# Hybrid decoder layer on eight cores: two gate SiLUs moved ahead of the first normalised chunk, transposes moved one gate product later

## The chip, the cores and the metric

The kernel runs on the 8 NeuronCores of one Trainium2 chip. Each core works alone on half a sequence: 4 sequences, two halves each, 1,024 tokens of its own on every core and 1,040 tokens ahead of them. The metric is the device time of the slowest core, in microseconds. TensorE (PE) multiplies matrices into eight banks of PSUM, ScalarE (ACT) applies functions, VectorE (DVE) does elementwise work and scans, GpSimd (POOL) and SyncE (SP) issue transfers (POOL also casts). The engines run side by side, each takes its own instructions in the order in which they are written, and they wait for one another only through semaphores.

## What is computed

One layer, with tokens as rows and width 2,048:

```python
z = rms_norm(h) @ w_in + b_in              # 5 blocks of 1024 columns
xc = causal_conv4(z_x);  y_lru = rg_lru(xc) * silu(z_g)
v  = z_a * sigmoid(z_b)                    # GLU
v  = causal_conv31(v);   v = silu(layer_norm(v))
y_conf = (v @ pw_w + pw_b) * silu(z_gc)    # z_gc: the gate of the convolution branch
out = h + rms_norm(concat(y_lru, y_conf) @ w_out)
```

## The kernel before

Weights and activations are bf16, sums are fp32. Channels lie on the partitions in most stages, in 8 blocks of 128. The program of every engine is an order written out by hand. Its stages on TensorE are: transposes of the normalised input together with the GLU products; then eight rounds `j` over the recurrent branch, each with the width-31 convolution of a part of the other branch; then the stage that is changed here; then the pointwise product (16 products of 8 matmuls, L603) and the output projection (512 matmuls, L612).

The changed stage begins with 16 **gate products** `m` = 0 to 15, called gc in the code. Each is 16 matmuls of 512 columns (L339, tile `win`) into bank `GC_BANK[m % 4]`. ScalarE empties that bank with `silu_gc(m)` (L805, into `yc`, semaphore `a_gc`). From `m` = 4 on a product waits until the bank is free, that is until `silu_gc(m - 4)` is done.

Between the products lies the layer norm. The convolution's output sits in `C` with 16 channels times 8 token phases on the partitions. Its sums over channels come from `stats()` (L504) after product 3. VectorE makes mean and variance, ScalarE makes `RSTD` from them with Ln and Exp (L816, L818). Then the 64 columns of `C` are handled in 8 **chunks** `a` of 8: VectorE subtracts the mean (`centre`, L1145) and multiplies by `RSTD` (`norm`, L1152), and ScalarE applies `silu_s(a)`, 8 SiLUs (L823, into `sprime`). TensorE turns each chunk round twice: `turn_tokens(a)`, 8 transposes of `sprime` (L551) into bank 6 or 7, which VectorE copies to `tt` (`evac_t1`, L1171); then `turn_channels(a)`, 8 transposes of `tt` (L563) into bank 3 or 4, which VectorE copies to `st` (`evac_t2`, L1176). VectorE's copies stand behind all its `centre` and `norm` work. The pointwise product reads all of `st`. Behind its last copy VectorE has the end of the last recurrence (`inject`, `scan_p`, `scan_o`, `y_lru`, 8 instructions), and only then the evacuation of the pointwise products (L1194, semaphore `v_pw`), for which the pointwise products from the ninth on wait.

GpSimd issues the loads of the output weights (`load_wout`, L1240) into buffers that the gate products and the chunks leave free. It waits for the products' semaphore `t_gc` and for that of `turn_tokens`, `t_t1`.

Of the kernel before, what the change touches and what calls it, by code (L numbers as in the profile page):

```python
# [21 lines left out]
PT = [(0, 348), (348, 346), (694, 346)]  # L22
OT = [(0, 512), (512, 512)]
GC_BANK = [0, 1, 2, 5]
PW_BANK = [3, 4, 6, 7, 0, 1, 2, 5]
NT = 17
HALO = 6

# [64 lines left out]
def slot_free(S, n):  # L93

    if n < 0:
        return {-3: (S.a_ub, u_n(7, 1)), -2: (S.v_v, u_n(7, 1)), -1: (S.a_ub, u_n(7, 0))}[n]
    j, i = n // 7, n % 7
    if i < 3:
        return S.v_xp, 3 * j + i + 1
    if i < 5:  # L100
        return S.a_g, 2 * j + i - 2
    return S.v_xo, 2 * j + i - 4


def win_q(kind, j):

    return {"ub": 2 * j, "ua": 2 * j + 1, "x": 16 + 2 * j, "g": 17 + 2 * j, "gc": 32 + j}[kind]
# [30 lines left out]
def build_program():  # L138
# [39 lines left out]
    with stack:  # L178
        S = Sems()
# [96 lines left out]
        def vcol(nm, j=0, n=1):  # L276
            return vecs[:, VC[nm] + j:VC[nm] + j + n]
# [42 lines left out]
        def _(e):  # L320
# [13 lines left out]
            def win_wait(q):  # L334
                e.wait_ge(d_win[win_slot(q)], 16 * win_turn(q))

            def proj(q, out, rhs, k0=0, k1=KT):
                for k in range(k0, k1):
                    ins = e.matmul(out, lhsT=WIN[win_slot(q)][:, k, :], rhs=rhs(k), start=(k == 0), stop=(k == KT - 1))  # L339
                return ins  # L340
# [113 lines left out]
            def conv4(own, j, t):  # L454
                t0, n = (OT if own else PT)[t]
                o = TP + t0 if own else t0
                sem, v = chain_free(S, "cv", own, j, t)
                e.wait_ge(sem, v)
                if own:
                    e.wait_ge(S.v_xo, 2 * j + 2)  # L460
                else:
                    e.wait_ge(S.v_xp, 3 * j + t + 1)
                    if t == 2:
                        e.wait_ge(S.v_xfix, j + 1)
                b = PSB[chain_bank("cv", own, j, t)]
                for k in range(4):
                    ins = e.matmul(b[:, 0:n], lhsT=dg4[:, j * 4 + k, :], rhs=XL[j % 2][:, o + k:o + k + n],  # L467
                                   start=(k == 0), stop=(k == 3))
                ins.then_inc(S.t_cv, 1)

            def gates(own, j, t):
                t0, n = (OT if own else PT)[t]
                xcb = XCBO if own else XCBP
                e.wait_ge(S.p_xcb, chain_n(own, j, t))
                sem, v = chain_free(S, "r", own, j, t)
                e.wait_ge(sem, v)
                e.matmul(PSB[chain_bank("r", own, j, t)][:, 0:n], lhsT=wga[:, j, :], rhs=xcb[:, t0:t0 + n],  # L477
                         start=True, stop=True).then_inc(S.t_ga, 1)
                sem, v = chain_free(S, "i", own, j, t)
                e.wait_ge(sem, v)  # L480
                e.matmul(PSB[chain_bank("i", own, j, t)][:, 0:n], lhsT=wgx[:, j, :], rhs=xcb[:, t0:t0 + n],  # L481
                         start=True, stop=True).then_inc(S.t_gx, 1)
# [16 lines left out]
            def stats():  # L499

                e.wait_ge(S.v_sum, 32)
                e.wait_ge(S.v_o32, 1)
                for i in range(4):
                    ins = e.matmul(PSB[6][:, 0:256], lhsT=ONES32, rhs=SUMS[:, i, :, :].rearrange("p a b -> p (a b)"),  # L504
                                   start=(i == 0), stop=(i == 3))
                ins.then_inc(S.t_sq, 1)
# [33 lines left out]
            def turn_tokens(a):  # L540

                e.wait_ge(S.a_s, 8 * a + 8)
                if a == 0:
                    e.wait_ge(S.v_var, 1)
                elif a == 1:
                    e.wait_ge(S.a_r, 40)
                    e.wait_ge(S.a_i, 40)
                else:
                    e.wait_ge(S.v_t1, a - 1)
                for g in range(8):  # L550
                    ins = e.transpose(out=PST[6 + a % 2][:, g, :], in_=SP_[:, 8 * a + g, :], identity=ident)  # L551
                ins.then_inc(S.t_t1, 1)

            def turn_channels(a):

                e.wait_ge(S.v_t1, a + 1)
                if a == 0:
                    e.wait_ge(S.a_r, 40)
                    e.wait_ge(S.a_i, 40)
                if a >= 2:  # L560
                    e.wait_ge(S.v_t2, a - 1)
                for q in range(NQ):
                    ins = e.transpose(out=PST[3 + a % 2][:, q, :], in_=TT[a % 2][:, q, :, :].rearrange("n g c -> n (g c)"),  # L563
                                      identity=ident)
                ins.then_inc(S.t_t2, 1)


            for m in range(16):
                j, h = m // 2, m % 2
                if m < 3:  # L570
                    sem, v = slot_free(S, (54, 55, 53)[m])
                    e.wait_ge(sem, v)
                elif m == 3:
                    e.wait_ge(S.v_c, 16)
                else:
                    e.wait_ge(S.a_gc, m - 3)
                win_wait(win_q("gc", j))
                proj(win_q("gc", j), PSB[GC_BANK[m % 4]], lambda k: HNT[:, k, 512 * h:512 * h + 512]).then_inc(S.t_gc, 1)
                if m == 0:
                    conv4(True, 7, 0)  # L580
                    conv4(True, 7, 1)
                elif m == 1:
                    gates(True, 7, 0)
                elif m == 2:
                    gates(True, 7, 1)
                elif m == 3:
                    stats()
                if 6 <= m < 14:
                    turn_tokens(m - 6)
                if 7 <= m < 15:  # L590
                    turn_channels(m - 7)


            e.wait_ge(S.d_pw, 128)
            e.wait_ge(S.v_t2, 8)
            for m in range(16):
                hh, co = m // 8, m % 8
                if 4 <= m < 8:
                    e.wait_ge(S.a_gc, 9 + m)
                elif m >= 8:  # L600
                    e.wait_ge(S.v_pw, m - 7)
                for ci in range(8):
                    ins = e.matmul(PSB[PW_BANK[m % 8]], lhsT=PW[ci][:, co * 128:(co + 1) * 128],  # L603
                                   rhs=ST[:, ci, 4 * hh:4 * hh + 4, :].rearrange("p a b -> p (a b)"), start=(ci == 0), stop=(ci == 7))
                ins.then_inc(S.t_pw, 1)
# [30 lines left out]
        def _(e):  # L636
# [165 lines left out]
            def silu_gc(m):  # L802
                j, h = m // 2, m % 2
                e.wait_ge(S.t_gc, m + 1)
                e.activation(out=YC[:, j, 512 * h:512 * h + 512], in_=PSB[GC_BANK[m % 4]], func=AF.Silu,  # L805
                             bias=vcol("b_in", 32 + j)).then_inc(S.a_gc, 1)
# [13 lines left out]
            def silu_s(a):  # L820
                e.wait_ge(S.v_cn, a + 1)
                for g in range(8 * a, 8 * a + 8):
                    e.activation(out=SP_[:, g, :], in_=C[:, g, :], func=AF.Silu, bias=vcol("lnbP", g),  # L823
                                 scale=vcol("lnwP", g)).then_inc(S.a_s, 1)

            GC_AFTER = [(2,), (3,), (4,), (5,), (6,), (7, 8), (9,), (10, 11)]
            for a in range(8):
                silu_s(a)
                for m in GC_AFTER[a]:
                    silu_gc(m)  # L830
# [21 lines left out]
        def _(e):  # L852
# [336 lines left out]
            for m in range(16):  # L1189
# [3 lines left out]
                y = YC[:, co, 512 * hh:512 * hh + 512]  # L1193
                e.scalar_tensor_tensor(out=y, in0=PSB[PW_BANK[m % 8]], scalar=vcol("pwb", co), in1=y, op0=ALU.add,  # L1194
                                       op1=ALU.mult).then_inc(S.v_pw, 1)
# [270 lines left out]
```

## Time and profile before

| what | value |
|---|---|
| median of 3 runs | 616.18 us (615.91 to 617.25) |
| span of the profiled execution, its slowest core (core 0) | 615.3 us |
| spans of its eight cores | 609.6 to 615.3 us |
| busy on core 0: PE, DVE, ACT | 94%, 55%, 48% |
| the changed stage on core 0 | about 393 to 469 us |
| pointwise product, then output projection | 469 to 497 us, 497 to 608 us |

The profiled execution's span runs from its first to its last instruction. It lies 0.9 us under the median of the runs and 0.6 us under the fastest; what lies around the span is not listed apart. Rows give the start of a group of instructions in us from the span's start, then how long the group took. A bracket at the end is the idle time of that engine just ahead and what ended it. Matmuls overlap: one of 512 columns is listed with 0.38 us, and 16 of them follow one another in 3.45 us. A few matmul records are missing, so a count of 15 or 31 can stand for 16 or 32.

### The profile page before, as it was taken

The page shows a single profiled execution, that of the slowest core. Times are in us where ns is not written, and L with a number is a line of the kernel's source. Part 1 is how long each engine was busy: PE and PEld are TensorE (multiplying, and loading weights), DVE is VectorE, ACT ScalarE, POOL GpSimd, SP SyncE. Part 2 cuts the span into 40 slices and gives each one's busy share as a digit, 9 for nine tenths or more (in the row PEclk, how much of TensorE's full clock was granted, in tenths as well). Part 3 has the DMA queues.
Part 4 walks back from the last instruction along what each step waited for, and adds up shares of the span by engine and source line. Part 5 has one row for each costly group of instructions (what it writes and reads, how often), then busy time and mean ns, then how long its engine had stood idle before and what let it go on. Part 6 is the DMA issues. An engine that isn't in the chain of part 4 may idle for free.

```text
span 615.3 us, 10932 instructions; the slowest of 8 cores (609.6 to 615.3 us)
## 1 busy us (share of the span) xinstructions
PE 575.8 (94%) x3815; PEld 317.3 (52%) x3872; DVE 340.3 (55%) x500; ACT 295.5 (48%) x450; POOL 85.8 (14%) x129
## 2 busy tenths in 40 slices
PE   4579899999999999999999999995999999999994
PEld 1567755555455555555565555542554444444442
DVE  4256455551124586878778686849327515344443
ACT  2349475651124757575766757337983004121211
POOL 1102001000102132231314131620210000000000
PEclk9999989999999999999999999997999999999998
DMA  8998999954899454444444452599997303444542
GB/s 182 235 225 232 229 225 236 229 108 88 150 182 157 79 105 79 78 77 79 77 78 81 80 97 55 82 163 167 163 157 161 135 1 126 148 138 136 159 160 93
DMA packets 30407, 83.57 MB, mean 136 GB/s; under 512 B 11249, under 2 KB 11377, under 8 KB 26993
## 3 DMA queue, kind: packets, MB, share of 16 engines
q0 software_dynamic: 11952, 43.52, 42.2%
q1 hardware_dynamic: 18402, 39.34, 21.1%
q8 instruction: 33, 0.54, 0.4%
q14 instruction: 20, 0.16, 0.1%
HBM read 115.82 MB, written 10.55 MB: 205 GB/s over the span
## 4 chain that ended last, share of the span: by engine, by line
PE 85%; DMA 7%; DVE 3%; issue 3%; ACT 2%; DVEq 0%; SPq 0%; ACTq 0%
PE ps L339 50%; PE ps L612 18%; DMA xs<-xo 7%; PE ps L603 4%; PE ps L467 4%; PE ps L494 3%; PE ps L330 2%; PE ps L477 1%; PE ps L481 1%; DVE c L1145 1%; PE ps L551 1%; PE ps L563 1%; ACT sprime L823 0%; DVE hnb L889 0%; DVE ip L1042 0%
## 5 line engine op out<-in xcount | busy, mean ns | idle before, releaser
L339 PE MATMUL ps<-hnt,win 128*128 128x512 bf16 (+3 forms) x1455 | 263.5, 335 | 16.7 <-ACT yc L805 6.6
L339 PEld LDWEIGHTS ps<-hnt,win 128*128 128x128 bf16 x1488 | 128.7, 99 | 130.6 <-issue 21.9
L845 ACT ACTIVATE jk<-ps 128x512 bf16<-128x512 f32 x32 | 19.1, 596 | 109.1 <-PE ps L612 108.8
L339 PE MATMUL ps<-hntp,win 128*128 128x346 bf16 (+2 forms) x576 | 66.0, 266 | 1.5 <-issue 1.3
L612 PE MATMUL ps<-wout,yl 128*128 128x512 bf16 x251 | 59.6, 379 | 0.3
L612 PE MATMUL ps<-wout,yc 128*128 128x512 bf16 x250 | 59.5, 379 | 0.3
L339 PEld LDWEIGHTS ps<-hntp,win 128*128 128x128 bf16 x576 | 42.8, 97 | 22.3 <-issue 1.7
L1205 DVE TENSOR_TENSOR outt<-ps,npost 128x512 f32<-128x512 f32 x32 | 22.0, 689 | 45.5 <-ACT jk L845 45.1
L1237 POOL DMA_DIRECT2D win<-w_in_r x36 | 19.2, 535 | 191.6 <-PE ps L339 114.3
L642 ACT ACTIVATE jk<-xs 128x2048 bf16<-128x2048 f32 (+1 forms) x17 | 32.4, 1906 | 20.8 <-DMA xs<-xo 18.7
L889 DVE SCALAR_TENSOR_TENSOR hnb<-xs,vecs,npre 128x2048 bf16<-128x2048 f32 (+1 forms) x17 | 39.9, 2350 | 1.8
L612 PEld LDWEIGHTS ps<-wout,yl 128*128 128x128 bf16 x256 | 25.1, 98 | 30.2
L612 PEld LDWEIGHTS ps<-wout,yc 128*128 128x128 bf16 x256 | 25.0, 98 | 30.3
L1245 POOL CAST xcbp<-xmp 128x346 bf16<-128x346 f32 (+1 forms) x24 | 30.9, 1289 | 24.3 <-DVE xmp L1022 24.1
L902 DVE SCALAR_TENSOR_TENSOR v<-ps,vecs,sg 128x512 bf16<-128x512 f32 x16 | 11.9, 748 | 37.5 <-PE ps L339 35.7
L467 PE MATMUL ps<-xl,dg__59 128*128 128x346 bf16 (+2 forms) x153 | 30.4, 336 | 0.4
L776 ACT ACTIVATE csq<-c 128x512 f32<-128x512 f32 x16 | 10.1, 630 | 38.7 <-DVE c L1088 38.7
L741 ACT ACTIVATE rp<-ps,vecs 128x346 f32<-128x346 f32 (+1 forms) x24 | 13.2, 549 | 30.5 <-DVE vecs L1051 16.6
L603 PE MATMUL ps<-st,pw 128*128 128x512 bf16 x126 | 27.7, 379 | 0.1
L339 PE MATMUL ps<-hnt,wine 128*128 128x512 bf16 x124 | 27.4, 379 | 0.2
L330 PE MATMUL ps<-ident,hnb 128*128 128x128 bf16 (+1 forms) x272 | 19.1, 227 | 8.1 <-DVE hnb L889 7.6
L657 ACT ACTIVATE sg<-ps,vecs 128x512 f32<-128x512 f32 x16 | 10.9, 687 | 32.8 <-PE ps L339 28.8
(129 smaller groups left out, 710.4 us busy)
## 6 DMA issues: line engine op xcount, KB each, us to landing
win<-w_in_r POOLq DMA_DIRECT2D x36, 512.0 KB, 8.6
dg<-taps POOLq DMA_DIRECT2D x16, 640.0 KB, 8.0
xs<-xo SPq DMA_DIRECT2D x8, 1024.0 KB, 12.6
xs<-xp SPq DMA_DIRECT2D x8, 1024.0 KB, 16.1
wout<-w_out POOLq DMA_DIRECT2D x16, 512.0 KB, 11.6
xe<-xo SPq DMA_DIRECT2D x8, 1024.0 KB, 5.7
out<-outt SPq DMA_DIRECT2D x32, 256.0 KB, 2.4
vd<-v SPq DMA_DIRECT2D x8, 264.0 KB, 9.5
```

Of the source, the lines that this page charges most:

```text
L330: ins = e.transpose(out=PST[TB + k // 8][:, k % 8, 0:n], in_=HNB[i % 3][0:n, k * 128:(k + 1) * 128], identity=ident[0:n, 0:n])
L339: ins = e.matmul(out, lhsT=WIN[win_slot(q)][:, k, :], rhs=rhs(k), start=(k == 0), stop=(k == KT - 1))
L467: ins = e.matmul(b[:, 0:n], lhsT=dg4[:, j * 4 + k, :], rhs=XL[j % 2][:, o + k:o + k + n], start=(k == 0), stop=(k == 3))
L494: ins = e.matmul(PSB[5][:, 128 * i:128 * i + 128], lhsT=DG[g4 % 2][:, 40 * i + 8 * m:40 * i + 8 * m + 8, :].rearrange("p a b -> p (a b)"), ...
L603: ins = e.matmul(PSB[PW_BANK[m % 8]], lhsT=PW[ci][:, co * 128:(co + 1) * 128], rhs=ST[:, ci, 4 * hh:4 * hh + 4, :].rearrange("p a b -> p ( ...
L612: return e.matmul(PSB[(i % 2) * 4 + dsl], lhsT=y[:, cc % 8, i * 128:(i + 1) * 128], rhs=WOUT[cc][:, dsl * 512:(dsl + 1) * 512], start=(cc ...
L642: e.activation(out=JK[0:n, :], in_=XS[i % 4][0:n, :], func=AF.Square, accum_out=SQ[i]).then_inc(S.a_sq, 1)
L845: e.activation(out=JK2, in_=PSB[(i % 2) * 4 + dsl], func=AF.Square, accum_out=OSQ[i][:, dsl:dsl + 1]).then_inc(S.a_osq, 1)
L889: e.scalar_tensor_tensor(out=HNB[i % 3][0:n, :], in0=XS[i % 4][0:n, :], scalar=RS[i], in1=NPRE[0:n, :], op0=ALU.mult, op1=ALU.mult).then_i ...
L1205: e.tensor_tensor(out=OUTT[i % 2][:, sl], in0=PSB[(i % 2) * 4 + dsl], in1=NPOST[:, sl], op=ALU.mult).then_inc(S.v_on, 1)
L1237: e.dma_start(out=WIN[win_slot(q)], in_=win_d[WIN_COL[q]]).then_inc(d_win[win_slot(q)], 16)
L1245: e.tensor_copy(out=(XCBO if own else XCBP)[:, t0:t0 + n], in_=(XO if own else XP)[:, t0:t0 + n]).then_inc(S.p_xcb, 1)
```

## The change

The diff has four parts. ScalarE runs `silu_gc(2)` and `silu_gc(3)` ahead of `silu_s(0)`, and of the later ones numbers 4 to 7 two chunks earlier and 8 to 10 one chunk earlier, so that one follows each chunk; number 11 stays behind the last chunk. TensorE runs the transposes of each chunk one product later than before. The first pointwise product waits for `st` chunk by chunk instead of once for all eight. The pointwise products use banks 6 and 7 first, and 3 and 4 after them.

```diff
-PW_BANK = [3, 4, 6, 7, 0, 1, 2, 5]
+PW_BANK = [6, 7, 3, 4, 0, 1, 2, 5]
...
-                if 6 <= m < 14:
-                    turn_tokens(m - 6)
                 if 7 <= m < 15:
-                    turn_channels(m - 7)
+                    turn_tokens(m - 7)
+                if m >= 8:
+                    turn_channels(m - 8)
...
             e.wait_ge(S.d_pw, 128)
-            e.wait_ge(S.v_t2, 8)
             for m in range(16):
...
                 for ci in range(8):
+                    if m == 0:
+                        e.wait_ge(S.v_t2, ci + 1)
...
-            GC_AFTER = [(2,), (3,), (4,), (5,), (6,), (7, 8), (9,), (10, 11)]
+            silu_gc(2)
+            silu_gc(3)
+            GC_AFTER = [(4,), (5,), (6,), (7,), (8,), (9,), (10,), (11,)]
```

On ScalarE, from the Exp that makes `RSTD` to the third chunk, the order before was this (`sprime` rows are `silu_s`, `yc` rows are `silu_gc`):

```order
L818 ACTIVATE rstd<-msq 128x128
L823 ACTIVATE sprime<-c,vecs 128x128 x8
L805 ACTIVATE yc<-ps,vecs 128x512
L823 ACTIVATE sprime<-c,vecs 128x128 x8
L805 ACTIVATE yc<-ps,vecs 128x512
```

It is now this; the lines of this code are numbered one higher:

```order
L819 ACTIVATE rstd<-msq 128x128
L806 ACTIVATE yc<-ps,vecs 128x512 x2
L824 ACTIVATE sprime<-c,vecs 128x128 x8
L806 ACTIVATE yc<-ps,vecs 128x512
L824 ACTIVATE sprime<-c,vecs 128x128 x8
```

Two gate SiLUs have moved from behind the first and the second chunk to a place ahead of the first.

On TensorE, from the statistics to the second `turn_channels`, the order before was this (`win_63` is products 4 and 5, `win_64` is 6 and 7, `win_65` is 8 and 9):

```order
L504 MATMUL ps<-sums,rstd 128x256 x4
L339 MATMUL ps<-hnt,win_63 128x512 x32
L339 MATMUL ps<-hnt,win_64 128x512 x16
L551 MATMUL ps<-ident,sprime 128x128 x8
L339 MATMUL ps<-hnt,win_64 128x512 x16
L551 MATMUL ps<-ident,sprime 128x128 x8
L563 MATMUL ps<-ident,tt_114 128x128 x8
L339 MATMUL ps<-hnt,win_65 128x512 x16
L551 MATMUL ps<-ident,sprime 128x128 x8
L563 MATMUL ps<-ident,tt_115 128x128 x8
```

It is now this:

```order
L504 MATMUL ps<-sums,rstd 128x256 x4
L339 MATMUL ps<-hnt,win_63 128x512 x32
L339 MATMUL ps<-hnt,win_64 128x512 x32
L551 MATMUL ps<-ident,sprime 128x128 x8
L339 MATMUL ps<-hnt,win_65 128x512 x16
L551 MATMUL ps<-ident,sprime 128x128 x8
L563 MATMUL ps<-ident,tt_114 128x128 x8
L339 MATMUL ps<-hnt,win_65 128x512 x16
L551 MATMUL ps<-ident,sprime 128x128 x8
L563 MATMUL ps<-ident,tt_115 128x128 x8
```

Products 6 and 7 now follow one another, and the first `turn_channels` stands behind product 8 instead of product 7. At the end of the stage (`win_68` is products 14 and 15) the order before was:

```order
L339 MATMUL ps<-hnt,win_68 128x512 x16
L563 MATMUL ps<-ident,tt_115 128x128 x8
L339 MATMUL ps<-hnt,win_68 128x512 x16
L603 MATMUL ps<-st,pw_105 128x512
```

It is now:

```order
L339 MATMUL ps<-hnt,win_68 128x512 x16
L551 MATMUL ps<-ident,sprime 128x128 x8
L563 MATMUL ps<-ident,tt_114 128x128 x8
L339 MATMUL ps<-hnt,win_68 128x512 x16
L563 MATMUL ps<-ident,tt_115 128x128 x8
L604 MATMUL ps<-st,pw_105 128x512
```

The last `turn_channels` now stands directly ahead of the pointwise product, where a gate product stood between them.

## Rows read from the trace of the kernel before

**Rows 1.** Timeline of TensorE, core 0, products 4 to 15 and what follows.

```profile
411.24 7.07 PE L339 MATMUL ps<-hnt,win 128*128 128x512 bf16 x31
424.87 6.10 PE L339 MATMUL ps<-hnt,win 128*128 128x512 bf16 x16 [6.55 <-ACT yc L805]
...
434.70 0.61 PE L551 MATMUL ps<-ident,sprime 128*128 128x128 bf16 x8
435.15 0.61 PE L563 MATMUL ps<-ident,tt 128*128 128x128 bf16 x8
435.60 3.62 PE L339 MATMUL ps<-hnt,win 128*128 128x512 bf16 x16
439.05 0.61 PE L551 MATMUL ps<-ident,sprime 128*128 128x128 bf16 x8
...
465.13 0.61 PE L563 MATMUL ps<-ident,tt 128*128 128x128 bf16 x8
...
469.03 11.17 PE L603 MATMUL ps<-st,pw 128*128 128x512 bf16 x50
```

**Rows 2.** Timeline of ScalarE, core 0, from the variance to the first gate SiLU.

```profile
412.67 1.28 ACT L816 ACT_TABLE_LOAD   x1 [4.72 <-DVE msq L1138]
413.97 0.40 ACT L816 ACTIVATE msq<-msq,vecs 128x128 f32<-128x128 f32 x1
414.46 0.31 ACT L818 ACTIVATE rstd<-msq 128x128 f32<-128x128 f32 x1
419.55 1.28 ACT L823 ACT_TABLE_LOAD   x1 [4.78 <-DVE c L1152]
420.84 3.19 ACT L823 ACTIVATE sprime<-c,vecs 128x128 bf16<-128x128 f32 x8
423.94 0.67 ACT L805 ACTIVATE yc<-ps,vecs 128x512 bf16<-128x512 f32 x1
```

**Rows 3.** Timeline of VectorE, core 0: first normalisation, first and last copies.

```profile
418.25 1.22 DVE L1152 TENSOR_TENSOR c<-c,rstd 128x1024 f32<-128x1024 f32 x1
...
431.88 0.68 DVE L1171 COPY tt<-ps 128x1024 bf16<-128x1024 bf16 x1
...
465.85 0.69 DVE L1176 COPY st<-ps 128x1024 bf16<-128x1024 bf16 x1 [2.99 <-PE ps L563]
...
477.01 4.04 DVE L1194 SCALAR_TENSOR_TENSOR yc<-ps,vecs,yc 128x512 bf16<-128x512 f32 x6
```

**Rows 4.** Timeline of TensorE, core 1, products 4 to 6.

```profile
407.27 7.07 PE L339 MATMUL ps<-hnt,win 128*128 128x512 bf16 x32
420.89 6.42 PE L339 MATMUL ps<-hnt,win 128*128 128x512 bf16 x16 [6.55 <-ACT yc L805]
```

**Rows 5.** Stage table, core 1: stretch, busy time by engine, granted clock, DMA.

```profile
416.00:417.00 1.00, 0.00 (x0) 0.00 (x0) 1.00 (x2) 0.99 (x2) 0.00 (x0) 0.68 0.93 156
```

**Rows 6.** Timeline of TensorE, core 7, products 4 and 5.

```profile
409.80 7.07 PE L339 MATMUL ps<-hnt,win 128*128 128x512 bf16 x32
```

**Rows 7.** Stage table, core 7, columns as in rows 5.

```profile
422.00:423.00 1.00, 0.00 (x0) 0.00 (x0) 1.00 (x2) 1.00 (x3) 0.00 (x0) 0.53 1.07 176
```

**Rows 8.** Timeline of TensorE, core 4, the same 32 matmuls twice.

```profile
36.19 3.57 PE L339 MATMUL ps<-hnt,win 128*128 128x128 bf16 x32 [3.10 <-DVE hnt L895]
...
47.85 1.95 PE L339 MATMUL ps<-hnt,win 128*128 128x128 bf16 x32
```

**Rows 9.** Stage table, core 0, an earlier stretch, columns as in rows 5.

```profile
78.00:80.00 2.00, 1.92 (x15) 0.76 (x13) 0.50 (x2) 1.98 (x3) 0.00 (x0) 0.59 1.04 250
80.00:82.00 2.00, 2.00 (x7) 0.76 (x6) 0.45 (x2) 1.34 (x2) 0.00 (x0) 0.56 0.99 253
```

**Rows 10.** Stage table, core 0, products 9 to 15, columns as in rows 5.

```profile
442.00:470.00 28.00, 27.84 (x194) 15.38 (x195) 10.42 (x13) 22.77 (x35) 3.72 (x7) 1.00 0.98 167
```

**Rows 11.** Timeline of GpSimd, core 0: the last load of output weights.

```profile
461.49 0.53 POOL L1240 DMA_DIRECT2D wout<-w_out  x1 [7.10 <-PE ps L339]
```

**Rows 12.** The page's part 6: issues, KB each, median us from issue to landing.

```profile
wout<-w_out POOLq DMA_DIRECT2D x16, 512.0 KB, 11.6
```

## The prediction, made before the changed kernel ran

> **What bounds the kernel now.** I read the stage on TensorE first, because the table above shows it busy 94% of the span. Its timeline holds one long wait [rows 1]: products 4 and 5 start at 411.24; 32 matmuls at 3.45 us for 16 put the place of product 6 at 411.24 + 6.90 = 418.14, yet it starts at 424.87, when ScalarE has emptied its bank. It is slow as well: its 16 matmuls take 6.10 us, where product 8, listed with the same 16, takes 3.62. From there on nothing is lost: 5.93 for product 6, 9 products of 3.45, and 16 groups of eight transposes at 0.45 (434.70 to 435.15) lead from 424.87 to 469.05, and the pointwise product starts at 469.03 [rows 1]. So this stage is TensorE's own work plus 6.73 us of delayed start plus 2.48 of half clock, 9.2 in all.
>
> ScalarE shows why product 6 waits [rows 2]. It finishes `RSTD` at 414.77 and then stands idle until VectorE has normalised the first chunk. That ends at 418.25 + 1.22 = 419.47 [rows 3], only then comes the table load (1.28), then eight SiLUs (3.19), then `silu_gc(2)`, which ends at 424.61. TensorE follows 0.26 later. The SiLU that frees the bank stands behind work that it has no need of.
>
> VectorE is the third view. It runs without a pause through means and norms up to its first copy, `evac_t1(0)`, at 431.88 to 432.56 (no idle stands ahead of it) [rows 3]. TensorE asks for that copy only at 435.15, at its first `turn_channels` [rows 1], so today it is 2.6 us early.
>
> **What the change does to each engine.** *ScalarE.* Product 2, whose bank `silu_gc(2)` reads, is long finished by 414.77. The table load costs what it cost ahead of the Ln (412.67 to 413.97, 1.30), so `silu_gc(2)` runs at 416.07 to 416.75 and `silu_gc(3)` ends near 417.3 (0.57 on, since neighbours overlap by 0.1) [rows 2]. Both lie in time in which ScalarE is idle now. The first chunk then starts at 419.55 without a load and ends at 422.74.
>
> *TensorE, start.* Product 6 finds its bank free and starts at 418.14, product 7 at 421.59. `turn_tokens(0)` comes at 425.04, 2.3 us after its SiLUs. Product 8 needs `silu_gc(4)`, which now ends near 423.3, and starts at 425.49. `turn_tokens(1)` at 428.94 needs the second chunk, done by 422.74 + 0.57 + 3.19 = 426.5. Then, at 429.39, stands `turn_channels(0)`.
>
> *TensorE, the new wait.* `turn_channels(0)` needs `evac_t1(0)`, and this edit does nothing to what VectorE runs before it. It ends at 432.56 as before; with about 0.3 to start a matmul (0.26 above) TensorE goes on at 432.85. That is a new wait of 3.46 us, and product 9 with all that follows is queued behind it. The copies, not ScalarE, set the restart: even if the two SiLUs came 3 us later than I think, the restart would not move.
>
> *TensorE, the rest.* From 432.85: one `turn_channels` (0.45), six rounds of a product with two groups (4.35 each, 26.1), product 15 (3.45), `turn_channels(7)` (0.45). The pointwise product starts at 463.30 instead of 469.03, **5.73 us earlier**. ScalarE keeps ahead: a chunk and a gate SiLU take at most 3.86 us [rows 2], a round 4.35.
>
> *The last chunk.* The first pointwise product now takes `st` piece by piece. From the start of the last `turn_channels` (465.13) to the end of its copy (466.54) it is 1.41 us [rows 1, 3]; with 0.3 for the wake-up 1.71. The eighth matmul stands 0.45 + 7 × 0.216 = 1.96 behind that start. The copy is hidden with 0.25 to spare, and if it were not, the loss is what is lacking. The new waits are costed at nothing, as transposes with waits of their own follow one another 0.45 apart. The exchange of banks costs nothing: the first two products take banks whose last copies are ahead of `turn_channels(7)` already.
>
> *What becomes tight.* VectorE's work behind the last copy takes 477.01 − 466.54 = 10.47 us [rows 3]. The last `turn_channels` now ends the stage, so this work moves less than TensorE does: copy done at 464.26, tail at 474.73, first evacuation at 475.4. The ninth pointwise product wants it at 463.30 + 8 × 1.73 = 477.1. It is hidden with 1.7 us to spare, where now there are about 5; every microsecond beyond is lost.
>
> *GpSimd and SP.* The loads of output weights wait for products and `turn_tokens` and are issued earlier with them; the last one, now at 461.49 [rows 11], takes about 11.6 us to land [rows 12], so it is there by 473 or sooner. The output projection begins near 490.9. Nothing is bought or lost.
>
> **The clock in the new wait.** Before a wait ends, the clock can fall, and then the matmuls behind it run at 1.2 instead of 2.4 GHz. When it fell in the old wait differs by core. On core 1 the last product ended at 414.34, and the share of 0.68 between 416 and 417 puts the fall at 416.4, 2.0 us later [rows 4, 5]. On core 7 it ended at 416.87 and the fall came at 422.06, 5.2 us later [rows 6, 7]. A wait of 3.46 lies between. The nearest wait in length, 3.10 us on core 4, was followed by matmuls at half speed: 3.57 us for what took 1.95 later [rows 8]. Core 0 shows a fall after less: 0.59 and 0.56 of full clock over two stretches of 2 us, a loss of 0.82 + 0.88 = 1.70 us [rows 9]. The dearest row is core 1's product 6, 6.42 against 3.62, 2.80 lost [rows 4]. So the price is 0 to 2.8. I take a short fall as in rows 9, less the part that lies in the wait itself (for a fall after 2.0 us, 1.4 us of it, half of which counts): 1.0 to 1.7, middle **1.4**. The time counted is that of the slowest of eight cores, and each of them has this wait, so one that falls is likely to be the one that counts.
>
> The Trainium skill, "TensorE: Matmul & The Clock Gate", section "HAM oscillation — how this bites in real kernels", has it that a matmul stream that stops for its data long enough starts its next group throttled, every time. The trace agrees where it waited 6.55 us (half speed after it on cores 0 and 1); by the rule the new wait is paid for too, which is the case that I forecast, and without it the time would be that of the first rival.
>
> **Sum.** 5.73 saved, 1.4 given back, 4.3 net. The profiled execution's span of 615.3 would become 611.0. It lies 0.9 under the median, 616.18, and the change touches nothing outside the span, so I predict **611.8 us**.
>
> **Rivals.** *The clock holds* on the cores that count: 616.18 − 5.73 = 610.4. For it: on core 7 the fall came 5.2 us after the last matmul, and TensorE is dense on both sides of the new wait. Against it: the two earlier falls above, and eight cores that must all be lucky. Chance 0.24.
>
> *A long fall*, as core 1 had: 616.18 − 5.73 + 2.8 = 613.3. For it, the row; against it, that wait was twice as long. Chance 0.09.
>
> *Hidden elsewhere:* VectorE's tail takes the place of the stage's end. If it were 5 us longer than 10.47, the ninth pointwise product would wait 3.3 us, and the time would be about 615. For it: the margin falls from 5 to 1.7. Against it: the same eight instructions on the same data, and ScalarE's part of it ends earlier too. Chance 0.03.
>
> *Slower:* the clock falls at the new wait and does not come back over the rounds of products and transposes behind it. At half clock a round takes 8.7 instead of 4.35; six rounds cost 26, a time of about 637. It decides at 5.73 us lost, 11.5 us at half clock. Against it: the same rounds ran at a granted 1.00 from 442 to 470 [rows 10]. Chance 0.04. The skill's same page, section "A second HAM failure mode: psum-queue depth-cycling", describes such a swing between bank changes; rows 10 do not show it here.
>
> **How the numbers follow.** My forecast (611.5 to 612.1) has 0.6. The range runs from 609.8, the clock holding with the runs' scatter below it, to 613.7, the long fall with scatter above, and leaves out some 15 in 100. No change is told from one of under 0.2%, 1.2 us, by a measurement of this kernel. Forecast, held clock and long fall all gain over 2 us: faster 0.92 with a little left out; slower 0.04; same 0.04.
>
> **What the new profile would show.** Right: product 6 follows product 5 at once; ScalarE's table load ends near 416; TensorE's one wait in the stage is at the first `turn_channels`, 3.3 to 3.5 us long, ended by VectorE's copy; a granted clock of 0.5 for some 2 to 3.5 us near it; the pointwise product starts about 4 us earlier. Wrong: a wait at product 6, a second wait in the rounds, a wait of VectorE's evacuations ahead of the ninth pointwise product, or a span that moves by another amount than the start of the pointwise product does.

## The result: 612.4 us, and the profile after

| | before | after |
|---|---|---|
| median of the same session | 617.25 us | 612.42 us |
| ratio of undisturbed runs | 1 | 0.9935, 95% interval 0.992 to 0.995 |
| span of the profiled execution (core 0 both times) | 615.3 us | 610.6 us |
| spans of the eight cores | 609.6 to 615.3 us | 605.3 to 610.6 us |
| from the end of the statistics (L504) to the pointwise product, eight cores | 56.9 to 58.0 us, mean 57.5 | 53.4 to 53.6 us, mean 53.6 |
| from the start of the pointwise product to the end, eight cores | 146.1 to 146.3 us | 146.2 us on each |

The medians are over all executions, the ratio leaves out those in which one die ran at a lower granted clock. The last two rows are read from the TensorE timeline of each core, and the first of them is called **the stage** below. Where the first record of the pointwise product is missing from a trace, the product is taken to start 0.216 us earlier, the time of one matmul. The stage has become 3.9 us shorter on average, 0.0065 of the whole is 4.0 us, and behind the stage nothing has moved. So the gain lies in this stage alone. (The span of core 0 fell by 4.7: 4.3 in the stage and 0.4 ahead of the statistics.)

The timeline of TensorE on core 0, which answers to [rows 1]:

```profile
409.15 1.89 PE L504 MATMUL ps<-sums,rstd 128*128 128x256 f32 x8
410.88 13.98 PE L339 MATMUL ps<-hnt,win 128*128 128x512 bf16 x63
424.69 0.61 PE L551 MATMUL ps<-ident,sprime 128*128 128x128 bf16 x8
425.35 3.40 PE L339 MATMUL ps<-hnt,win 128*128 128x512 bf16 x15
428.59 0.61 PE L551 MATMUL ps<-ident,sprime 128*128 128x128 bf16 x8
432.56 1.01 PE L563 MATMUL ps<-ident,tt 128*128 128x128 bf16 x8 [3.36 <-DVE tt L1174]
433.36 4.68 PE L339 MATMUL ps<-hnt,win 128*128 128x512 bf16 x16
437.88 0.61 PE L551 MATMUL ps<-ident,sprime 128*128 128x128 bf16 x8
...
463.96 0.61 PE L563 MATMUL ps<-ident,tt 128*128 128x128 bf16 x8
464.62 17.65 PE L604 MATMUL ps<-st,pw 128*128 128x512 bf16 x80
```

Products 4 to 7 are one row of 13.98 us without a gap; the wait of 6.55 us and the slow product behind it are gone. In their place stands one wait of 3.36 us at the first `turn_channels`, ended by VectorE's copy, and behind it transposes and a product at less than full speed: product 9 takes 4.68 us where 3.62 is usual, its transposes 1.01 where 0.61 is usual. All eight cores have this wait, 3.36 long on each.

ScalarE, which answers to [rows 2]:

```profile
414.10 0.31 ACT L819 ACTIVATE rstd<-msq 128x128 f32<-128x128 f32 x1
414.43 1.28 ACT L806 ACT_TABLE_LOAD   x1
415.72 1.26 ACT L806 ACTIVATE yc<-ps,vecs 128x512 bf16<-128x512 f32 x2
419.20 3.19 ACT L824 ACTIVATE sprime<-c,vecs 128x128 bf16<-128x128 f32 x8 [2.22 <-DVE c L1155]
```

The table load and both gate SiLUs fit into the idle time; 2.22 us of it are left, and the first chunk starts without a load. VectorE, which answers to [rows 3]:

```profile
431.52 1.28 DVE L1174 COPY tt<-ps 128x1024 bf16<-128x1024 bf16 x2
...
464.68 0.69 DVE L1179 COPY st<-ps 128x1024 bf16<-128x1024 bf16 x1 [2.99 <-PE ps L563]
...
475.84 4.70 DVE L1197 SCALAR_TENSOR_TENSOR yc<-ps,vecs,yc 128x512 bf16<-128x512 f32 x7
```

Its first copy still begins about 20.5 us behind the end of the statistics (431.52 − 411.04; before 431.88 − 411.40), and two copies now follow at once, since the second chunk is already waiting. The stage table of core 0 (columns as in [rows 5]; the third number from the end is the granted clock) shows the clock:

```profile
430.00:432.00 2.00, 0.00 (x0) 0.00 (x0) 2.00 (x3) 2.00 (x6) 0.79 (x2) 1.00 1.03 172
432.00:434.00 2.00, 1.44 (x10) 1.14 (x11) 1.12 (x3) 2.00 (x6) 0.00 (x0) 0.52 1.05 168
434.00:436.00 2.00, 2.00 (x7) 0.72 (x6) 0.37 (x1) 2.00 (x6) 0.00 (x0) 0.63 1.09 178
436.00:440.00 4.00, 3.95 (x31) 2.30 (x31) 1.29 (x2) 4.00 (x11) 0.53 (x1) 1.00 1.03 162
```

With full clock counted as 1 and half clock as 0.5, the 0.52 puts the fall near 432.1, some 0.5 us ahead of the restart, and the 0.63 puts the return to 2.4 GHz at 435.5. On the other cores the fall came later against the restart, and on cores 2, 6 and 7 only 0.8 to 1.2 us behind it. TensorE on core 7, where the transposes behind the wait still run at full speed and the product behind them is slow:

```profile
430.68 0.61 PE L563 MATMUL ps<-ident,tt 128*128 128x128 bf16 x8 [3.36 <-DVE tt L1174]
431.12 5.30 PE L339 MATMUL ps<-hnt,win 128*128 128x512 bf16 x16
```

The granted clock there was 0.96 between 430 and 432 and 0.50 between 432 and 434, so it fell near 431.85.

### The profile page after: what moved, and what is told of

It reads as the page before. It is cut to its first block, busy times and chain, and to the rows that moved or that the text cites. A ratio compares the mean times of both kernels' runs of the same rounds, so it can differ in the third digit from the quotient of the medians.

```text
span 610.6 us, 10940 instructions; the slowest of 8 cores (605.3 to 610.6 us)
## 1 busy us (share of the span) xinstructions
PE 575.5 (94%) x3816; PEld 319.8 (52%) x3872; DVE 339.9 (56%) x500; ACT 295.5 (48%) x450; POOL 85.7 (14%) x129
## 4 chain that ended last, share of the span: by engine, by line
PE 86%; DMA 5%; DVE 4%; issue 3%; ACT 1%; DVEq 0%; SPq 0%; ACTq 0%
PE ps L339 50%; PE ps L613 18%; DMA xs<-xo 5%; PE ps L604 4%; PE ps L467 4%; PE ps L494 3%; PE ps L330 2%; DVE c L1148 1%; PE ps L477 1%; PE ps L481 1%; PE ps L563 1%; DVE c L1155 1%; PE ps L551 0%; DVE hnb L892 0%; DVE ip L1045 0%
## 5 line engine op out<-in xcount | busy, mean ns | idle before, releaser
L339 PEld LDWEIGHTS ps<-hnt,win 128*128 128x128 bf16 x1488 | 130.2, 100 | 122.2 <-issue 11.3
L643 ACT ACTIVATE jk<-xs 128x2048 bf16<-128x2048 f32 (+1 forms) x17 | 32.4, 1906 | 25.2 <-DMA xs<-xo 20.5
L824 ACT ACTIVATE sprime<-c,vecs 128x128 bf16<-128x128 f32 x64 | 25.5, 498 | 2.2 <-DVE c L1155 2.2
```

What stands on the lines that cost most here:

```text
L643: e.activation(out=JK[0:n, :], in_=XS[i % 4][0:n, :], func=AF.Square, accum_out=SQ[i]).then_inc(S.a_sq, 1)
```

## The experiments

My theory was that the two edits work only together, that VectorE's first copy sets the restart, and that the fall of the clock costs 1 to 2 us beside the wait. The main rivals were that one part alone brings the gain, that the pace behind the wait is set by ScalarE so that the wait can't be removed, and that the clock costs nothing. The first four kernels ran in one session (before: 615.73 us median), the last three in another (before: 615.5).

| kernel | median us | ratio to before, 95% interval | stage, eight cores |
|---|---|---|---|
| ScalarE's part alone | 615.4 | 0.9995 (0.9979 to 1.001) | 56.7 to 58.0, mean 57.4 |
| TensorE's part alone | 615.24 | 0.9987 (0.997 to 1.0004) | 56.5 to 58.1, mean 57.4 |
| whole change, copies early | 606.38 | 0.9856 (0.9828 to 0.9885) | 48.4 on each |
| whole change, wait filled | 609.48 | 0.9898 (0.9873 to 0.9923) | 51.9 to 52.0 |
| before, table load alone | 613.28 | 0.9967 (0.9949 to 0.9984) | 55.4 to 56.7, mean 56.1 |
| whole change, one wait for `st` | 613.0 | 0.9955 (0.9936 to 0.9975) | 54.6 to 54.7 on six, 55.8 on two |
| copies early, old transposes | 609.71 | 0.9899 (0.9863 to 0.9935) | 50.8 to 50.9 |

**ScalarE's part alone.** The kernel before, with this:

```diff
-            GC_AFTER = [(2,), (3,), (4,), (5,), (6,), (7, 8), (9,), (10, 11)]
+            silu_gc(2)
+            silu_gc(3)
+            GC_AFTER = [(4,), (5,), (6,), (7,), (8,), (9,), (10,), (11,)]
```

> ScalarE's part alone: the two gate SiLUs go ahead of the first chunk, the transposes stay where they were before. Theory (the parts work only together, and the restart is set by VectorE's first copy): product 6 starts at once, near 418.1, but the first turn_tokens then waits some 1.4 us for its SiLUs, and the first turn_channels, reached near 427.4, waits 5 to 5.5 us for the copy that ends near 432.6. The pointwise product could start at 466.8 at full clock; the clock falls in so long a wait and costs 1.7 to 2.8, so it starts at 468.5 to 469.5 on a core like core 0 and the time is 615 to 616.5, no change that can be told. Rival (the gain is ScalarE's: a bank freed and a table load hidden): about 612, as with the whole change.

TensorE on core 5, the slowest:

```profile
409.33 10.52 PE L339 MATMUL ps<-hnt,win 128*128 128x512 bf16 x48
421.11 0.61 PE L551 MATMUL ps<-ident,sprime 128*128 128x128 bf16 x8 [1.25 <-ACT sprime L823]
...
431.01 1.01 PE L563 MATMUL ps<-ident,tt 128*128 128x128 bf16 x8 [5.39 <-DVE tt L1173]
```

Product 6 follows at once (48 matmuls in one row), and what the bank no longer costs is waited for in two other places: 1.25 us for the first chunk, 5.4 for VectorE's copy. The stage is that of before, 57.4 against 57.5. ScalarE's edit alone is worth nothing that can be told.

**TensorE's part alone.** The changed kernel with the `GC_AFTER` of before:

```diff
-            silu_gc(2)
-            silu_gc(3)
-            GC_AFTER = [(4,), (5,), (6,), (7,), (8,), (9,), (10,), (11,)]
+            GC_AFTER = [(2,), (3,), (4,), (5,), (6,), (7, 8), (9,), (10, 11)]
```

> TensorE's part alone: transposes one product later, split waits and the exchange of banks, with ScalarE's order of before. Theory: product 6 waits some 6.5 us for its bank as before and loses about 2.5 to the clock; behind it TensorE has the same work in another order and no new wait, because the copy is ready when the first turn_channels comes; the pointwise product starts near 469 and the time is 616, no change. Rival (later transposes alone give slack that is worth time): 612 to 614.

TensorE on core 1:

```profile
423.10 9.18 PE L339 MATMUL ps<-hnt,win 128*128 128x512 bf16 x32 [6.55 <-ACT yc L806]
...
436.47 0.61 PE L563 MATMUL ps<-ident,tt 128*128 128x128 bf16 x8
```

The old wait is whole, and no wait stands at the first `turn_channels`. By the stage, 57.4 again, this part alone is worth nothing either. Together they save 4.0 us.

**Whole change, copies early.** VectorE's order only:

```diff
             for a in range(4):
                 norm(a)
                 centre(4 + a)
-            for a in range(4, 8):
-                norm(a)
...
-            for a in range(8):
+            evac_t1(0)
+            norm(4)
+            norm(5)
+            evac_t1(1)
+            evac_t2(0)
+            norm(6)
+            norm(7)
+            for a in range(2, 8):
```

> The whole change, and VectorE makes the first two copies of turned tokens and the first copy of turned channels between the norms of chunks 3 to 7 instead of behind them all. Theory (the new wait is only VectorE's order): the wait at the first turn_channels goes from 3.4 us to under 0.5, the clock stays at 1.00 there, the pointwise product starts 4.5 to 5 us earlier than in the changed kernel (near 460 on a core like core 0), and the time is 607 to 608.5. Rival (ScalarE's chunks or the bank waits set the pace behind it, so that the wait only moves to a later round): 610.5 to 612.5, with a new wait of 2 us or more in a later round.

TensorE on core 6, then VectorE there:

```profile
411.49 13.98 PE L339 MATMUL ps<-hnt,win 128*128 128x512 bf16 x63
...
429.20 0.61 PE L551 MATMUL ps<-ident,sprime 128*128 128x128 bf16 x8
429.65 0.61 PE L563 MATMUL ps<-ident,tt 128*128 128x128 bf16 x8
430.09 3.62 PE L339 MATMUL ps<-hnt,win 128*128 128x512 bf16 x16
```

```profile
427.59 0.68 DVE L1171 COPY tt<-ps 128x1024 bf16<-128x1024 bf16 x1
428.19 2.35 DVE L1155 TENSOR_TENSOR c<-c,rstd 128x1024 f32<-128x1024 f32 x2
430.46 0.68 DVE L1171 COPY tt<-ps 128x1024 bf16<-128x1024 bf16 x1
431.06 0.68 DVE L1176 COPY st<-ps 128x1024 bf16<-128x1024 bf16 x1
```

The copy ends at 428.27, ahead of the first `turn_channels` at 429.65, and no wait is left in the stage on any core. It takes 48.4 us, which is 12 products of 3.45 and 16 groups of transposes at 0.45 (48.6, less the overlap with the statistics): TensorE's own work and nothing else. At 606.4 us, some 9 us under before, this is the fastest version, and a little faster than expected.

**Whole change, wait filled.** 15 matmuls whose result nobody reads, ahead of the first `turn_channels`; the outputs stay as they are:

```diff
+                if m == 8:
+                    for k in range(15):
+                        e.matmul(PSB[3], lhsT=WIN[win_slot(win_q("gc", 4))][:, k, :], rhs=HNT[:, k, 0:512],
+                                 start=(k == 0), stop=(k == 14))
                 if m >= 8:
                     turn_channels(m - 8)
```

> The whole change, and TensorE runs 15 more matmuls of 512 columns, whose result nobody reads, into bank 3 ahead of the first turn_channels, where it waits. They take 3.2 us, about the length of the wait. Theory (the fall of the clock costs 1.2 to 1.7 us beside the wait): no fall, product 9 takes 3.6 us instead of 4.7, the pointwise product starts 1.1 to 1.7 us earlier than in the changed kernel, time 610.7 to 611.3. Rival (the fall costs nothing, the wait alone counts): 612.4 or, with the end of the added matmuls late, 612.6.

TensorE on core 6, and its row in the stage table:

```profile
427.22 3.40 PE L592 MATMUL ps<-hnt,win 128*128 128x512 bf16 x15
430.74 0.61 PE L563 MATMUL ps<-ident,tt 128*128 128x128 bf16 x8
431.18 3.62 PE L339 MATMUL ps<-hnt,win 128*128 128x512 bf16 x15
```

```profile
427.00:431.00 4.00, 3.88 (x27) 1.87 (x25) 3.97 (x5) 4.00 (x11) 1.05 (x2) 1.00 1.02 166
```

The restart comes as late as in the changed kernel (430.74 is 21.5 us behind the end of the statistics, as 432.56 is there), but the clock stays at 1.00 and product 9 takes 3.62. The stage is 1.4 to 1.7 us shorter than in the changed kernel: that is the price of the fall. What is left to the version with early copies, 51.94 − 48.42 = 3.52, is the price of the wait alone. By the ratios this kernel gained a little more on the kernel before than expected (6.3 against 4.9 to 5.5 us, the interval reaching from 4.7 to 7.8); by the stage it is 5.5, of which 1.6 lie beyond the changed kernel.

**Before, table load alone.**

```diff
+            e.activation(out=vcol("tmp"), in_=vcol("one"), func=AF.Silu)
             GC_AFTER = [(2,), (3,), (4,), (5,), (6,), (7, 8), (9,), (10, 11)]
```

> The kernel before, with one SiLU of 128 values put ahead of the first chunk on ScalarE, so that the table of SiLU is loaded while ScalarE waits for VectorE; its result is not used. Theory (of the old wait of 6.55 us, 1.3 us were the table load behind the first chunk's wait, the rest the chunk itself): the wait at product 6 is 5.2 to 5.4 us, the clock falls as before, the stage from the end of the statistics to the pointwise product is 55.8 to 56.8 us instead of 56.9 to 58.0, and the time is 0.7 to 1.5 us under before, at the edge of what can be told. Rival (the table load is most of what the change hides): 2 us or more.

TensorE on core 4, its slowest:

```profile
418.68 6.45 PE L339 MATMUL ps<-hnt,win 128*128 128x512 bf16 x16 [5.28 <-ACT yc L805]
```

The wait falls from 6.55 to 5.28, by the 1.27 us of the load. The stage is 1.4 shorter on average, two cores under the range that I gave because the clock cost them less (product 6 takes 5.12 and 5.37 there, 5.66 to 6.45 on the others). The ratio says 2.0 us, more than the 0.7 to 1.5 expected, and its interval (1.0 to 3.1 us) does not exclude the rival's 2 us, but the wait and the stage do: most of what the change removes is the chunk, not the load.

**Whole change, one wait for `st`.**

```diff
             e.wait_ge(S.d_pw, 128)
+            e.wait_ge(S.v_t2, 8)
...
-                    if m == 0:
-                        e.wait_ge(S.v_t2, ci + 1)
```

> The changed kernel, with the first pointwise product waiting for all eight pieces of st ahead of its first matmul, as before. Theory (the last copy takes 1.41 us from the start of the last turn_channels, and a wake-up 0.3, which the seven matmuls ahead of the eighth hide): TensorE waits 1.0 to 1.3 us ahead of the pointwise product on every core, the stage is 54.7 to 55.0 us instead of 53.5 to 53.9, the time some 1.2 us above that of the changed kernel (ratio to before near 0.995). Rival (the split wait is worth nothing): no wait there, stage 53.6.

TensorE on core 1, then on core 5:

```profile
464.50 0.61 PE L563 MATMUL ps<-ident,tt 128*128 128x128 bf16 x8
466.05 14.19 PE L603 MATMUL ps<-st,pw 128*128 128x512 bf16 x65 [0.94 <-DVE st L1178]
```

```profile
426.33 1.01 PE L563 MATMUL ps<-ident,tt 128*128 128x128 bf16 x8 [3.36 <-DVE tt L1173]
427.13 6.05 PE L339 MATMUL ps<-hnt,win 128*128 128x512 bf16 x16
```

The pointwise product waits 0.94 us, just under what I gave, and the stage is 1.1 longer: without the split the order of the transposes would give back a quarter of the gain. Cores 5 and 6 show something else, a long fall at the same wait of 3.36 us: the clock fell some 1.1 us ahead of the restart (0.80 between 424 and 426 on core 5), stayed down about twice as long as on the other cores, product 9 takes 6.05 us on core 5, and their stage is another 1.1 longer. Why these two differ is not shown.

**Copies early, old transposes.** ScalarE's part as in the first experiment and VectorE's order as in the third, on the kernel before:

> ScalarE's part of the change and VectorE's copies between the norms, with TensorE's order, waits and banks of before. Theory (with the copies early, the later transposes are worth only the waits for ScalarE's first chunk and for the first copy): a wait of 1.25 us at the first turn_tokens as in the run with ScalarE's part alone, one of 0.7 to 1.2 us at the first turn_channels, no fall of the clock, stage 50.3 to 50.9 us against 48.4 with the whole change and the copies early, time 608 to 609.5. Rival (once the copies are early the place of the transposes does not matter): stage 48.4 to 49, time as with the whole change and the copies early, 606 to 607.

TensorE on core 7:

```profile
421.53 0.61 PE L551 MATMUL ps<-ident,sprime 128*128 128x128 bf16 x8 [1.25 <-ACT sprime L823]
...
426.90 0.61 PE L563 MATMUL ps<-ident,tt 128*128 128x128 bf16 x8 [0.86 <-DVE tt L1170]
```

The two waits are there, the clock does not fall, and the stage is 50.85 us on all cores, 2.4 more than with the transposes moved: 1.25, 0.86 and a rest of 0.3. The rest is what a wait costs beyond its listed length: a group of eight transposes is listed with 0.61 but the next one follows after 0.45, and a wait ends that overlap, 0.16 each time and twice here. (In the same way the wait of 3.36 costs 3.52 from start to start.) So the later transposes keep a worth of their own once the copies are early, but a smaller one than the copies have.

## Why the prediction was right

- **What is removed.** Right: product 6 starts at once, and both SiLUs and the load lie in ScalarE's idle time, at the places given (a load 0.02 behind the Exp, 2.3 us between the first chunk's SiLUs and the `turn_tokens` that wants them).
- **The new wait.** Right in place, cause and size: the first `turn_channels`, VectorE's copy, 3.36 us listed. The prediction counted 3.46 from start to start; the experiments give 3.52, which is the listed 3.36 and 0.16 of lost overlap. Moving the copy took the wait away, so the cause is shown.
- **What follows.** Right: no second wait in the rounds, and the stage on core 0 is 53.4 us, where 57.6 − 4.3 = 53.3 was predicted.
- **The last chunk.** Right, though its cover was the smallest: no wait ahead of the pointwise product. With the cover taken away it costs 1.1 where 1.71 − 0.45 = 1.26 was worked out.
- **VectorE's tail.** Right: its first evacuation ends at 475.84 + 0.67 = 476.5, and the ninth pointwise product is due at 464.4 + 13.8 = 478.2, so 1.7 us are left, as predicted.
- **The clock.** The direction was right, the size a little low. I took 1.4 from a range of 1.0 to 1.7 and gave a held clock 24 in 100. It fell on all eight cores and cost 1.4 to 1.7, on six of them over 1.6. What was off is the part taken off as lying in the wait, 1.4 us of half clock: on core 0 it was 0.5 us, and on cores 2, 6 and 7 nothing, because the clock fell only after the restart. That also answers the argument for the rival of a held clock, the late fall on core 7 [rows 6, 7]: to resume ahead of the fall did not avert it. With the middle of the measured prices, 1.65, the sum would have given 612.1. The rival of a long fall was no idle one: it came on two of eight cores in the run with one wait. The rivals of a held clock and of a clock that stays down are out, by the stage tables.
- **From the span to the time.** Off. The prediction put 0.9 us between the span of one execution and the median of others. In the result and in all the experiments, wherever time and spans of the same execution are listed, the time lies 1.5 to 1.65 us above the longest span; the predicted span of 611.0 would then have made 612.5 or a little more. On core 0 the parts came out closer than the total: the stage 53.4 for 53.3, the span 610.6 for 611.0. The median, 612.4, lies inside the range but above the 611.5 to 612.1 that had the chance of 0.6. What makes the 0.6 us between 611.8 and 612.4 is not shown: the interval of the ratio, a gain of 3.1 to 4.9 us, holds the predicted 4.3 as well.
- **Not tried:** the remark that the two SiLUs could come 3 us later without harm, the exchange of banks by itself, and the later transposes with early copies but ScalarE's order of before.

## What to carry to other kernels

A wait that is removed is worth no more than the distance to the next thing that is late: here each edit alone was worth nothing, both together 4 us, and a reordering of copies on a third engine 5 us more. So follow the chain past the wait until an instruction is found that nothing delays. On an engine that works in order, put a short copy that another engine will wait for ahead of long passes whose results are needed later. And price a wait on TensorE with what the clock does behind it, which here was almost half as much as the wait.

## What was not expected of the hardware

A wait of 3.36 us made the clock fall on 16 of 16 cores (eight in the changed kernel, eight in the run with one wait); with the same wait filled by matmuls it fell on none of eight. The fall need not come within the wait: on six of the 16 TensorE had run again for 0.5 to 1.2 us before it, and the price was paid all the same. On core 7 the fall came 4.5 us behind the last matmul ahead of the wait, not far from the 5.2 us there in the old wait [rows 6, 7]. The price was 1.4 to 1.7 us on 14 of the 16 and 2.8 on two, with the same work on either side. Waits of 1.25 and 0.86 us, 4.5 us apart, made it fall on none of eight.
